# Reordering the first norm and the head of the input projection in a one-core hybrid decoder step

**Trace summary.** One profiled execution on the slowest core, in us unless ns is written; L12 is line 12 of the kernel. 1 busy time (PEld: TensorE's weight loads), 2 busy tenths in 40 slices (PEclk: granted clock), 3 DMA queues, 4 the chain that ended last, 5 costly groups with the idle time before them and its releaser, 6 DMA issues.

```text
span 2640.2 us, 37271 instructions
## 1 busy us (share of the span) xinstructions
PE 2379.6 (90%) x14199; PEld 2007.2 (76%) x14199; DVE 1539.5 (58%) x2017; ACT 1055.5 (40%) x1276; POOL 202.1 (8%) x147
## 2 busy tenths in 40 slices
PE   6589999488756959999999998999999999999997
PEld 2189999356544959888888887888888888888885
DVE  0276766444317657767777666645555555555555
ACT  1156778111102333354555544444433333333333
POOL 0000000266512000000000022000000000000000
PEclk8789999699967989999999999999999999999998
DMA  9645544288754644466677778865666666666662
GB/s 377 254 143 175 181 168 159 87 310 321 297 193 191 225 158 168 140 201 213 198 229 255 259 278 319 307 211 196 231 242 235 230 235 238 238 231 233 233 231 105
DMA packets 135238, 587.10 MB, mean 222 GB/s; under 512 B 11708, under 2 KB 61252, under 8 KB 75368
## 3 DMA queue, kind: packets, MB, share of 16 engines
q1 hardware_dynamic: 124928, 530.43, 56.3%
q0 software_dynamic: 10224, 55.51, 5.8%
HBM read 540.08 MB, written 45.80 MB: 222 GB/s over the span
## 4 chain that ended last, share of the span: by engine, by line
PE 79%; DMA 8%; DVE 7%; issue 2%; ACT 1%; POOL 1%; SPq 1%; DVEq 0%; ACTq 0%; POOLq 0%
PE ps L517 76%; DVE sb L1363 5%; DMA a_dram<-sb 3%; DMA sb<-in_w_ada 3%; PE ps L552 2%; DVE sb L1366 1%; DVE sb L1369 1%; SPq L441 1%; DMA sb<-rows_dram 0%; POOL sb L2086 0%; PE ps L520 0%; POOL sb L2181 0%; DMA sb<-in_state_gdn 0%; ACT sb L1346 0%; PE ps L904 0%
## 5 line engine op out<-in xcount | busy, mean ns | idle before, releaser
L517 PE MATMUL ps<-sb,sb 128*128 128x512 f32 (+5 forms) x13130 | 2236.4, 332 | 176.4 <-DVE sb L1363 100.5
L517 PEld LDWEIGHTS ps<-sb,sb 128*128 128x128 f32 x13130 | 1963.1, 192 | 494.0 <-issue 156.7
L1363 DVE TENSOR_TENSOR sb<-sb,sb 128x2048 fp32r<-128x2048 f32 (+13 forms) x616 | 1047.7, 1718 | 431.7 <-ACT sb L1071 404.5
L1071 ACT CAST sb<-sb 128x2048 fp32r<-128x2048 f32 x340 | 648.0, 1906 | 528.7 <-PE ps L517 528.5
L1363 DVE TENSOR_TENSOR sb<-sb,ps 128x256 f32<-128x256 f32 (+3 forms) x193 | 93.9, 491 | 315.3 <-ACT sb L1283 126.3
L1283 ACT COPY sb<-ps 128x256 f32<-128x256 f32 x128 | 47.8, 374 | 381.4 <-PE ps L517 381.4
L552 PE MATMUL ps<-sb,sb 128*32 128x512 f32 x768 | 117.7, 708 | 35.2 <-DMA sb<-in_w_ada 23.8
L2086 POOL TENSOR_TENSOR sb<-sb,sb 128x1024 f32<-128x1024 f32 (+2 forms) x61 | 121.4, 2006 | 71.3 <-PE ps L517 39.7
L1363 DVE TENSOR_TENSOR sb<-ps,sb 128x256 f32<-128x256 f32 (+7 forms) x54 | 18.8, 379 | 165.5 <-PE ps L517 159.7
L1369 DVE SCALAR_TENSOR_TENSOR sb<-sb,sb,sb 128x288 f32<-128x288 f32 (+3 forms) x192 | 86.8, 476 | 21.8 <-DMA sb<-v_dram 4.3
L552 PEld LDWEIGHTS ps<-sb,sb 128*32 128x32 f32 x768 | 18.5, 119 | 83.4 <-DMA sb<-in_w_ada 52.8
(11 more groups left out here) (163 smaller groups left out, 595.8 us busy)
## 6 DMA issues: line engine op xcount, KB each, us to landing
sb<-in_peer_u SPq DMA_DIRECT2D x128, 1024.0 KB, 5.1
sb<-in_peer_v SPq DMA_DIRECT2D x128, 1024.0 KB, 5.2
sb<-in_w_ada SPq DMA_DIRECT2D x96, 1024.0 KB, 7.8
sb<-in_w_in SPq DMA_DIRECT2D x52, 1024.0 KB, 4.8
sb<-in_w_out SPq DMA_DIRECT2D x16, 1024.0 KB, 4.9
sb<-in_w_q SPq DMA_DIRECT2D x16, 1024.0 KB, 4.8
a_dram<-sb SPq DMA_DIRECT2D x128, 128.0 KB, 5.2
g_dram<-sb SPq DMA_DIRECT2D x8, 2048.0 KB, 12.5
```

The costliest lines, as they stand in the source:

```text
L517: return pe.matmul(out, l, r, start=start, stop=stop)
L1071: act.copy(whi[:, slot % 2], wring[:, slot]).then_inc(sem("hi_ready"), 1)
L1363: return dve.tensor_tensor(out, x, y, op)
```

**Timings so far.**

| what | value |
|---|---|
| time, median of 3 runs | 2645.21 us (2643.8 to 2650.35) |
| span of the profiled execution | 2640.2 us; its time is not listed apart from the three runs |
| TensorE (PE) busy | 2379.6 us, 90% of the span |
| VectorE (DVE) busy | 1539.5 us, 58% |
| ScalarE (ACT) busy | 1055.5 us, 40% |
| GpSimd (POOL) busy | 202.1 us, 8% |
| TensorE on the chain that ended last | 79% of the span |
| data moved | 587.10 MB, mean 222 GB/s |

**Computes.**

```python
mod = (silu(c) @ w_ada + b_ada)            # 2048 -> 6 * 2048, for 9 sequences
sh1, sc1, g1, sh2, sc2, g2 = split(mod, 6)
hm = rmsnorm(x, norm1_w) * (1 + sc1) + sh1
z, xbc, dt_raw, qkv, a_raw, b_raw, gate = split(hm @ w_in)
xbc, qkv = silu(causal_conv(xbc)), silu(causal_conv(qkv))
dt = softplus(dt_raw + dt_bias); g = -exp(A_log) * softplus(a_raw + bias); beta = sigmoid(b_raw)
y = ssd_scan(...); o = gdn_scan(...)       # the two mixers
x = x + g1 * (norms and gates of y, o) @ w_out
x = x + g2 * peer(rmsnorm(x, norm2_w) * (1 + sc2) + sh2)   # product-key experts
out = rmsnorm(x, final_norm_w)
```

**Change tried.** The reciprocal root and the scaling of x by it now stand ahead of the wait for the modulation, and the modulation of the prompt and sample columns follows in four groups. TensorE takes the small product in four groups of four blocks, each when its quarter of hT is there, in bank 5, with one modulation tile ahead of each group: four modulation tiles that ran late (one turn) are now part of the first stage (N_FIRST is 36 where it was 32), and one ada_rest turn goes. ScalarE casts h1h, and the first two weight tiles, ahead of the sigmoid and the exponentials. VectorE takes the low halves of the activations and of the first two tiles ahead of the softplus, whose steps are put between the first four convolutions; TensorE's first tile waits for hTl by quarters. The hunks that are left out replace N_ADA1 by N_FIRST in counts and column offsets.

```diff
--- before.py
+++ after.py
@@ -46,8 +46,10 @@
 NE = 128
 GDN_STEPS = 12
 SLOTS = 4
-N_ADA1, N_CONV, N_GATE, N_ADA2, N_OUT, N_Q = 32, CT, 16, 64, 16, 16
-T_CONV = N_ADA1
+N_ADA1, N_CONV, N_GATE, N_OUT, N_Q = 32, CT, 16, 16, 16
+N_FIRST = N_ADA1 + SLOTS
+N_ADA2 = 96 - N_FIRST
+T_CONV = N_FIRST
 T_GATE = T_CONV + N_CONV
 T_ADA2 = T_GATE + N_GATE
 T_OUT = T_ADA2 + N_ADA2
@@ -256,7 +258,7 @@
         mixl = view(left[0], KT, T, of=F32R)
         tail_off = left[0]
         SR = view(left[0], 32, 3, TS)
-        adasb = view(left[0] + 768, 512)
+        adasb = view(SB - 560, 512)
         h1h, h1h_f = take_r(KT, T)
         mixh = view(zg_off, KT, T, of=F32R)
         mixh_f = mixh.bitcast(F32)
@@ -423,11 +425,11 @@
                     sp.dma_start(wsm, a["w_small"]).then_inc(sem("ld_wsm"), 16)
                     sp.dma_start(csi, a["conv_state"]).then_inc(sem("ld_csi"), 16)
 
-            tiles(a["w_ada"], gemm_done, 0, N_ADA1, first=1)
+            tiles(a["w_ada"], gemm_done, 0, N_FIRST, first=1)
             four(a["w_in"], gemm_done, T_CONV)
             tiles(a["w_in"], lo_ready, 0, N_CONV + N_GATE, first=1)
-            four(a["w_ada"], lo_ready, L_OUT, t0=N_ADA1)
-            tiles(a["w_ada"], gemm_done, T_ADA2, N_ADA2, t0=N_ADA1, first=1)
+            four(a["w_ada"], lo_ready, L_OUT, t0=N_FIRST)
+            tiles(a["w_ada"], gemm_done, T_ADA2, N_ADA2, t0=N_FIRST, first=1)
             four(a["w_out"], gemm_done, T_OUT)
             tiles(a["w_out"], lo_ready, L_OUT, N_OUT, first=1)
             tiles(a["w_q"], lo_ready, L_Q, N_Q)
@@ -519,10 +521,12 @@
             def tr(out, in_):
                 return pe.transpose(out, in_, ident[0:in_.shape[0], 0:in_.shape[0]])
 
-            def tile(out, b, n, high, low):
+            def tile(out, b, n, high, low, groups=None):
 
                 pe.wait_ge(sem("hi_ready"), n + 1)
                 for k in range(KT):
+                    if groups is not None and k % 4 == 0:
+                        pe.wait_ge(sem("hl_ready"), groups + k // 4 + 1)
                     mm(out, whi[:, b, k, :], high[:, k, :], k == 0, False)
                     mm(out, whi[:, b, k, :], low[:, k, :], False, False)
                 pe.wait_ge(sem("lo_ready"), n + 1)
@@ -572,14 +576,21 @@
             norm(KT)
             ada_first(4, N_ADA1 // SLOTS)
 
-            pe.wait_ge(sem("h_ready"), 4)
+
             pe.wait_ge(sem("ld_wsm"), 16)
-            for k in range(KT):
-                last = mm(ps[0:32, 6, 0:T], wsm[:, k, :], hT[:, k, :], k == 0, k == KT - 1)
+            for g in range(SLOTS):
+                pe.wait_ge(landed[g], N_ADA1 // SLOTS * 16 + 16)
+                ada_part(g)
+                pe.wait_ge(sem("h_ready"), g + 1)
+                for k in range(4 * g, 4 * g + 4):
+                    last = mm(ps[0:32, 5, 0:T], wsm[:, k, :], hT[:, k, :], k == 0, k == KT - 1)
             last.then_inc(sem("small_done"), 1)
-
-            pe.wait_ge(sem("hl_ready"), 4)
-            with pe.Fori(0, N_CONV // SLOTS) as i:
+            ada_turn(N_FIRST // SLOTS, N_ADA1 * NC)
+
+            for s in range(SLOTS):
+                pe.wait_ge(sem("raw_ready"), 3 * (s + 1))
+                tile(ps[:, s, 0:T], s % 2, s, h1h, hTl, groups=None if s else 0)
+            with pe.Fori(1, N_CONV // SLOTS) as i:
                 for s in range(SLOTS):
                     pe.wait_ge(sem("raw_ready"), i * (3 * SLOTS) + 3 * (s + 1))
                     tile(ps[:, s, 0:T], s % 2, i * SLOTS + s, h1h, hTl)
...
@@ -785,7 +796,8 @@
             for half in range(2):
                 for h in range(4):
                     norm(1)
-                ada_rest(2 + half)
+                if half:
+                    ada_rest(2)
 
 
             pe.wait_ge(sem("mixl_ready"), 2)
@@ -1052,9 +1064,33 @@
             root(1.0 / D, epsc[:, 0:1])
             ada_first(4, N_ADA1 // SLOTS)
 
+            def high(slot, lands, done):
+
+                if done is not None:
+                    act.wait_ge(gemm_done, done)
+                act.wait_ge(sem(f"w_landed{slot}"), lands)
+                act.copy(whi[:, slot % 2], wring[:, slot]).then_inc(sem("hi_ready"), 1)
+
+            def high_h(k, dst):
+
+                for j in range(0, KT, 4):
+                    act.wait_ge(sem("h_ready"), 4 * k + j // 4 + 1)
+                    act.copy(dst[:, j:j + 4, :], hT[:, j:j + 4, :]).then_inc(sem("hth_ready"), 1)
+
+            def high_after(i, s, t0):
+
+                high((s + 2) % SLOTS, i * 16 + (t0 // SLOTS * 16 + 16 + 16 * ((s + 2) // SLOTS)), None)
+
+            high_h(0, h1h)
+            act.wait_ge(gemm_done, N_FIRST)
+            act.wait_ge(sem("ada_ps"), N_ADA1 // SLOTS)
+            act.copy(adasb, ps[:, 6, :]).then_inc(sem("ada_sb"), 1)
+            for s in range(2):
+                high(s, T_CONV // SLOTS * 16 + 16, None)
+
             act.wait_ge(sem("small_done"), 1)
             act.wait_ge(sem("abs_ready"), 1)
-            act.activation(sgr, ps[0:32, 6, 0:T], ACT.Sigmoid).then_inc(sem("sg_ready"), 1)
+            act.activation(sgr, ps[0:32, 5, 0:T], ACT.Sigmoid).then_inc(sem("sg_ready"), 1)
             act.wait_ge(sem("ld_par"), 16)
             act.activation(rbias2[:, 0:1], ralog, ACT.Exp).then_inc(sem("sg_ready"), 1)
             act.wait_ge(sem("abs_ready"), 1)
@@ -1062,27 +1098,6 @@
 
             act.wait_ge(sem("ld_csi"), 16)
             act.wait_ge(sem("raw_zero"), 1)
-
-            def high(slot, lands, done):
-
-                if done is not None:
-                    act.wait_ge(gemm_done, done)
-                act.wait_ge(sem(f"w_landed{slot}"), lands)
-                act.copy(whi[:, slot % 2], wring[:, slot]).then_inc(sem("hi_ready"), 1)
-
-            def high_h(k, dst):
-
-                for j in range(0, KT, 4):
-                    act.wait_ge(sem("h_ready"), 4 * k + j // 4 + 1)
-                    act.copy(dst[:, j:j + 4, :], hT[:, j:j + 4, :]).then_inc(sem("hth_ready"), 1)
-
-            def high_after(i, s, t0):
-
-                high((s + 2) % SLOTS, i * 16 + (t0 // SLOTS * 16 + 16 + 16 * ((s + 2) // SLOTS)), None)
-
-            high_h(0, h1h)
-            for s in range(2):
-                high(s, T_CONV // SLOTS * 16 + 16, None)
             with act.Fori(0, N_CONV // SLOTS) as i:
                 for s in range(SLOTS):
                     samp = raw[:, s, 3 + TP:RAW].rearrange("p (b w) -> p b w", w=4)
...
@@ -1209,7 +1224,8 @@
                     root(1.0 / P, epsc[:, 0:1])
                 if h % 4 == 3:
                     root(1.0 / P, epsc[:, 0:1])
-                    ada_rest(2 + h // 4)
+                if h == 7:
+                    ada_rest(2)
 
             act.wait_ge(sem("mix_ready"), 1)
             act.copy(mixh[:, 0:8], cv[:, TX:TX + 8, :]).then_inc(sem("mixh_ready"), 1)
@@ -1405,32 +1421,22 @@
                 dve.wait_ge(sem("h_ready"), 4 * k + 4)
                 dve.engine_nop().then_inc(sem("norm_free"), 1)
 
+            r = inv_root()
+            for g in range(0, KT, 4):
+                st.mark(tt(hT[:, g:g + 4], xT[:, g:g + 4], over(r, 4), ALU.mult))
+            st.settle()
+            dve.engine_nop().then_inc(sem("norm_free"), 1)
             dve.wait_ge(sem("ada_ps"), N_ADA1 // SLOTS)
             link(tt(mod[:, 0:32, :], ps[:, 7, 0:32 * NC].rearrange("p (n c) -> p n c", c=NC),
                     over(bada[:, 0:32], NC, 2), ALU.add))
-            modulated(n1w, 0, 16, 0)
-
-
-            dve.wait_ge(sem("small_done"), 1)
-            link(ts(xbr, ps[0:32, 6, 0:T], rbias, None, ALU.add))
-            stt(abr, xbr, -1.0, xbr, ALU.mult, ALU.max).then_inc(sem("abs_ready"), 1)
-            dve.wait_ge(sem("exp_ready"), 1)
-            link(ts(z1r, abr, 2.0, None, ALU.add))
-            link(dve.reciprocal(z1r, z1r))
-            link(tt(z1r, z1r, abr, ALU.mult))
-            link(tt(z2r, z1r, z1r, ALU.mult))
-            link(ts(polyr, z2r, 1.0 / 17, None, ALU.mult))
-            for c in (15, 13, 11, 9, 7, 5, 3):
-                link(stt(polyr, polyr, 1.0 / c, z2r, ALU.add, ALU.mult))
-            link(stt(polyr, polyr, 1.0, z1r, ALU.add, ALU.mult))
-            link(ts(polyr, polyr, 2.0, None, ALU.mult))
-            link(stt(spr, xbr, 0.0, polyr, ALU.max, ALU.add))
-            dve.wait_ge(sem("sg_ready"), 2)
-            link(ts(dAr, spr, rbias2[:, 0:1], -1.0, ALU.mult, ALU.mult))
-            link(dve.tensor_copy(smp[:, 8:16], spr[:, TP:T]))
-            dve.tensor_copy(smp[:, 16:24], sgr[:, TP:T]).then_inc(sem("small_rows"), 1)
-            dve.wait_ge(sem("small_rows"), 1)
-            dve.sem_inc(sem("dA_ready"), 1)
+            link(stt(mod[:, 16:32, :], mod[:, 16:32, :], 1.0, over(n1w, NC, 2), ALU.add, ALU.mult))
+            st.mark(tt(hT[:, :, TP:T], hT[:, :, TP:T], mod[:, 16:32, 1:NC], ALU.mult))
+            for g in range(0, KT, 4):
+                for j in range(g, g + 4):
+                    st.mark(ts(hT[:, j, 0:TP], hT[:, j, 0:TP], mod[:, 16 + j, 0:1], mod[:, j, 0:1], ALU.mult, ALU.add))
```

(103 more changed lines are left out.)

**Predicted.** One chain, not an engine's total, sets the time: modulation sum, norm, small product, softplus, low halves, tile 0. Tile 0 24 us earlier, less 1 of stalls, plus 2 at the late turn: 2645.2 - 25 = 2620 us, range 2611 to 2631.

**Effect.** Faster: a run takes 1.0% less time than it did.

| kernel | median of the runs | lowest to highest | profiled execution: time, span |
|---|---|---|---|
| before, timed beside the changed one | 2647.78 us (4 runs) | 2643.8 to 2651.1 us | span 2640.2 us |
| changed | 2616.45 us (4 runs) | 2613.84 to 2617.1 us | 2617.1 us, span 2615.5 us |

The ratio is 0.9895 with a 95% interval of 0.988 to 0.991: the changed kernel is faster by 24 to 32 us of 2648. By the two profiled spans it is 24.7 us.

What follows compares the result with a forecast made beforehand.

Steps and rivals of the forecast that it cites:

- The norm's scaling off the wait for the modulation: Ahead of the small product: reciprocal and four scalings, 6.9 us, leave the wait; first quarter of normalised rows near 104.4 us.
- The small product by groups: On TensorE beside the norm: 9.7 us of product plus about 4 us of modulation tiles between groups, done at 118 us.
- Two short operations and one quarter of the low halves: On VectorE behind the small product: 1 us and 1.2 us, without softplus; tile 0 near 120.5 us, 24 us earlier.
- 13 us of softplus on VectorE: Some 13 us of softplus goes between the first convolutions, where VectorE has room; 1 us of stalls allowed.
- 2 us for the late modulation turn that went: At the mixer's end: without the fourth late turn the low halves move forward perhaps 2 us, not the whole turn.
- The way to end slower: Extra megabytes delay the projection's first tiles, softplus starves the first low halves: about 2653 us; chance of slower 0.02.

**Why the prediction was right.**

The main cause is the order of VectorE's and ScalarE's work behind the small product: 12.3 of the 26.2 us by which tile 0, the first tile of the input projection, starts earlier. (Both are counted from VectorE's read of the modulation sum, which itself came 0.4 us earlier.) Between the end of the small product and the first low half of the activations lay 13.2 us before and 0.9 after. The new order put alone into the kernel before started tile 0 12.8 us earlier and brought the median from 2647.0 to 2629.61 us; the old order put back into the changed kernel cost 12.7 us at tile 0 and 11.2 us of time.

The forecast followed the right chain. It had 25 us from 2645.2 to 2620 us; measured were 2647.78 and 2616.45 us, 31.3 us by the medians, with the changed kernel's time within the range.

Step by step:

- The norm's scaling off the wait for the modulation, so that the first quarter of the normalised rows is there near 104.4 us: right, 103.97 us. With the reciprocal and scalings put back behind the wait tile 0 came 4.4 us later, not the 6.9 us of their durations, because the product by groups hides the later ones. The forecast's sum had used only the first quarter, which is why this did not hurt it.
- The small product by groups, with 9.7 us of product and 4 us of modulation tiles behind that quarter, done near 118 us: the mechanism was right and the size off; it ended at 115.4 us. This is the term that was mis-sized. Three modulation tiles of 1.08 us lay between the groups, not 4 us of them, since the first ran before the first quarter was there; and the product cost 8.1 us of TensorE in place of 9.7, since its clock was granted in full from 107 us on. The forecast had taken the duration from a row that held 4.8 us at half clock. What the clock does to this product is shown by the same product in one block right behind the four tiles: 7.12 us at full clock.
- Two short operations and one quarter of the low halves between the small product and tile 0: right, 0.9 us and 1.3 us where 1 and 1.2 were forecast. Waiting for one quarter of the low halves and not for four is 3.8 us of the gain (5.1 us before, 1.3 after).
- 13 us of softplus on VectorE, spread between the first convolutions for 1 us of stalls: the 13.2 us before were read wrongly, since 3.6 of them VectorE waited for ScalarE's table loads and functions, and the softplus itself took 8.5 (130.48 to 139.00 us). Stalls there were none beyond a wait of 0.96 us inside tile 0, whose first 32 products had taken 4.66 us where they took 5.98 before. From the start of tile 0 to the first gate tile, behind all 36 tiles, it took 213.5 us before and 213.4 after, and 213.3 to 214.2 in all eight traces.
- 2 us for the late modulation turn that went, and not the whole turn: 2.3 us between these two traces, 29.35 to 27.06 us from the first late norm to the output projection. The reason given was right, VectorE's eight norms end nearly as late as the turn, but the size depends on one transfer: with the four tiles put back in a late turn it was again 27.06 us. Taken with the 1.1 us that the tiles cost at the front, their move is worth about nothing: 2619.0 us without it, with an interval of the ratio to the kernel before (0.9872 to 0.991) that holds the changed kernel's 0.9895.
- The way to end slower, by tiles that land late and low halves that starve, did not come: the extra tiles landed beside VectorE's work, and the first tiles of the projection were cast (from 114.15 us) before the low halves asked for them.

So the gain at tile 0 is 12.3 us of order, 3.8 us of waiting by quarters, and 10.1 us of a small product that ends earlier. Of the last, 7.2 us are the norm's last quarter coming sooner (14.4 us after the sum before, 7.2 after). Most of the rest is TensorE's clock, by the product in one block: 2.6 us shorter than before, and tile 0 0.6 us later than with the groups, in one run.

That the two profiled spans differ by 24.7 us, so near the forecast's 25, owes something to luck. They hold 6.1 us lost in the delta-net loop and 3.1 us won in the sample tokens' step behind it, and no step of the forecast had either. That step took 50.3 us before and 47.2 after, but both values came under the old front as under the new one.

What stays open is what the loop's 6.1 us come from, and the difference between the 24.7 us of the two spans and the 31 us of the medians. The profiled execution of the kernel before was a quick one: a span of 2640.2 us at a mean granted clock of 0.949, where 11 later runs had 2641.0 to 2650.5 us at 0.942 to 0.948. The interval of the ratio, 24 to 32 us, holds both numbers.

**What to carry to other kernels.**

Where the profile shows an engine waiting, list all that stands between its last input and its start, and ask of each operation whether the start needs it: here 12 of 26 us were a computation, with its waits, that only a much later stage reads. Of work that is taken ahead of a wait, count what delays the first piece that the next engine can take, not the sum of the durations. And look at the granted clock before a duration is taken over from a row: the 9.69 us read from behind 14.6 us of idle held 4.8 us at half clock, and the same product took 7.12 us right behind other work.

**What the runs showed of the hardware.**

TensorE's granted clock was 0.50 for the first 4.8 us of the small product behind 14.6 us of idle, and 0.99 behind that; in the run with the product in one block behind four short modulation tiles it stayed at 1.00 through the product. The two cost 9.69 and 7.12 us. The Trainium skill, in "TensorE: Matmul & The Clock Gate", Part 1, names two states, 1.2 GHz when idle and 2.4 GHz when busy. The trace agrees on the two levels, and shows the lower one still holding through those 4.8 us of work. In the changed kernel the first group of the product ran at 0.50 from 104 to 107 us, so the one tile ahead of it and 1.74 us of idle did not keep the clock there.

The switch of ScalarE's function table took 1.28 us each time, and the activation started 0.01 us behind it (126.95 to 128.23 us before, the sigmoid at 128.24). "ScalarE: Activation LUTs" of the Trainium skill, section "What ACT_TABLE_LOAD costs", gives about 2.66 us for a switch, of which 1.38 us is a drain. Here only the 1.28 us of the load is seen, both behind a wait of 26.55 us and in the next switch (128.64 us), 0.02 us behind the sigmoid.

Not expected was how much stretches of unchanged code differ between executions: the delta-net loop took 256.3 to 262.4 us in eight traces (where an effect of the changed code ahead of it is not ruled out), and the stretch from the first small products of the sample step to the first late norm took either 47.2 us (five traces) or 50.3 us (three), with both values under the old front and under the new one. In that stretch one sequence of 72 TensorE records took 14.26 us at a granted clock of 0.55 in the kernel before and 11.65 us at 0.68 in the changed one. It took 14.0 to 14.3 us in the three longer traces and 11.4 to 11.7 in the five shorter ones, which is most of the 3.1 us.
